# One core of Trainium2: the RWKV-7 state of a head pair stored as 128x64, with its products cut into halves of TensorE

## The diff under test

- `s0` and `stmp` hold only the two 64x64 blocks of a head pair, one above the other, as 128x64.
- In `old_state` the product with `s0` becomes two, one for each head, on 64 partitions each (`lo:hi`), and the two heads' results go to two PSUM banks; `copy_r` reads both banks.
- The state's increment is formed by products with 64 columns of weights each, in the two column halves of TensorE, with 64 columns of data instead of 128.
- `advance` works on 64 columns, and the mask `headones` is no longer needed; the prompt state is written by 2 instructions instead of 4.
- For y, the product with `s0` becomes two of 64 partitions by 64 columns. GpSimd adds the value matrices of the two directions (`mat[..., 3]`) once for each pair, and one product of each head with the sum replaces two.
- `keep_busy` and `old_state` use other PSUM places.

```diff
--- before.py
+++ after.py
@@ -148,10 +148,10 @@
                 last = pe.matmul(token_sums(q)[:, tt:tt + 1], h[:, 4, tt * P:(tt + 1) * P], C("rsel")[:, 0:1], start=True, stop=True)
             return last
 
-        def keep_busy(pe, bank, n):
+        def keep_busy(pe, bank, n, at=0):
 
             for _ in range(n):
-                pe.matmul(ps[:, bank, 0:P], ident, ident, start=True, stop=True)
+                pe.matmul(ps[:, bank, at:at + P], ident, ident, start=True, stop=True)
 
         def V(name, a=0, b=None):
             lo, hi = VEC[name]
@@ -663,7 +663,7 @@
             kp = ca(2, NT, P)
             tokm = ca(NT, 4, P)
             vtok = ca(NT, P)
-            s0 = ca(2, NT, P)
+            s0 = ca(2, NT, HD)
             rs = ca(4, P)
             bon = ca(T)
             lw0 = ca(T)
@@ -674,7 +674,7 @@
             ctr = ca(NT)
             stin = ca(2, HD)
             sout = ca(2, HD)
-            stmp = ca(2, P)
+            stmp = ca(2, HD)
             ecc = ca(2, NT)
             raw, shf, rkv, kk = x[:, 0:2], x[:, 2:4], x[:, 4:7], x[:, 7]
             lw = (lw0, kk)
@@ -831,10 +831,10 @@
 
                         pe.wait_ge(sem("s0_ready"), 1).then_inc(sem("s0_ready"), -1)
                         for q, (z, tt) in enumerate(steps[j]):
-                            pe.matmul(ps[:, bank, q * P:(q + 1) * P], ar[:, z, tt, 0], s0[:, z, tt], start=True, stop=False)
-                            for hh in range(2):
-                                lo, hi = hh * HD, hh * HD + HD
-                                last = pe.matmul(ps[:, bank, q * P + lo:q * P + hi], mat[:, tt, z, hh, 2], vtok[:, tt, lo:hi], start=False, stop=hh == 1)
+                            for hh, (lo, hi) in enumerate(HALF):
+                                pe.matmul(ps[:, bank + hh, q * HD:(q + 1) * HD], ar[lo:hi, z, tt, 0], s0[lo:hi, z, tt], start=True, stop=False)
+                            for hh, (lo, hi) in enumerate(HALF):
+                                last = pe.matmul(ps[:, bank + hh, q * HD:(q + 1) * HD], mat[:, tt, z, hh, 2], vtok[:, tt, lo:hi], start=False, stop=True)
                         last.then_inc(sem("r_ready"), 1)
 
                     def heads(following):
@@ -872,9 +872,10 @@
                                     last = pe.transpose(pair(1)[:, k * P:(k + 1) * P], rkv[:, VV, k * P:(k + 1) * P], ident)
                                 last.then_inc(sem("vtok_ready"), 1)
                         pe.wait_ge(sem("mat_read"), 4).then_inc(sem("mat_read"), -4)
+                        pe.sem_inc(sem("mat_masked"), 1)
                         pe.wait_ge(sem("tok_copied"), 2).then_inc(sem("tok_copied"), -2)
                         pe.wait_ge(sem("vtok_copied"), 1).then_inc(sem("vtok_copied"), -1)
-                        old_state(0, 1)
+                        old_state(0, 0)
 
                         seen = {"x_new": 0, "yw_copied": 0}
 
@@ -968,7 +969,7 @@
 
                         for j, cells in enumerate(steps):
                             if j:
-                                old_state(j, 6)
+                                old_state(j, 5)
                                 if following:
                                     ahead(3 * j)
                                 pe.wait_ge(sem("r_copied"), 1).then_inc(sem("r_copied"), -1)
@@ -980,33 +981,36 @@
                             if following:
                                 ahead(3 * j + 1)
                             if not following or j == 1:
-                                keep_busy(pe, 5, 3)
+                                keep_busy(pe, 5, 3, 3 * P)
                             pe.wait_ge(sem("u_copied"), 1).then_inc(sem("u_copied"), -1)
                             if j == ST - 1:
                                 break
                             if j == 1:
                                 pe.wait_ge(sem("s_read"), 1).then_inc(sem("s_read"), -1)
                             for q, (z, tt) in enumerate(cells):
-                                pe.matmul(ps[:, 4, q * P:(q + 1) * P], tokm[:, tt, 2 + z], vtok[:, tt], start=True, stop=False)
-                                last = pe.matmul(ps[:, 4, q * P:(q + 1) * P], tokm[:, tt, z], us[:, z, tt], start=False, stop=True)
+                                for lo, hi in HALF:
+                                    pe.matmul(ps[lo:hi, 4, q * HD:(q + 1) * HD], tokm[:, tt, 2 + z, lo:hi], vtok[:, tt, lo:hi], start=True, stop=False)
+                                for lo, hi in HALF:
+                                    last = pe.matmul(ps[lo:hi, 4, q * HD:(q + 1) * HD], tokm[:, tt, z, lo:hi], us[:, z, tt, lo:hi], start=False, stop=True)
                             last.then_inc(sem("s_ready"), 1)
                             if not following or j == 1:
-                                keep_busy(pe, 5, 5)
+                                keep_busy(pe, 5, 5, 3 * P)
                             if following:
                                 ahead(3 * j + 2)
 
                         for tt in range(NT):
                             for z in range(2):
-                                last = pe.matmul(pair(3)[:, tt * P:(tt + 1) * P], s0[:, z, tt], ar[:, z, tt, 1], start=z == 0, stop=False)
+                                for lo, hi in HALF:
+                                    last = pe.matmul(pair(3)[lo:hi, tt * P:(tt + 1) * P], s0[lo:hi, z, tt], ar[lo:hi, z, tt, 1], start=z == 0, stop=False)
                             if following and tt == NT - 1:
                                 last.then_inc(sem("ar_read"), 1)
                             for z in range(2):
-                                for hh in range(2):
-                                    lo, hi = hh * HD, hh * HD + HD
+                                for hh, (lo, hi) in enumerate(HALF):
                                     pe.matmul(pair(3)[lo:hi, tt * P:(tt + 1) * P], us[:, z, tt, lo:hi], mat[:, tt, z, hh, 1], start=False, stop=False)
-                                for hh in range(2):
-                                    lo, hi = hh * HD, hh * HD + HD
-                                    last = pe.matmul(pair(3)[lo:hi, tt * P:(tt + 1) * P], vtok[:, tt, lo:hi], mat[:, tt, z, hh, 3], start=False, stop=z == 1)
+                            if tt == 0:
+                                pe.wait_ge(sem("mat_joined"), 1).then_inc(sem("mat_joined"), -1)
+                            for hh, (lo, hi) in enumerate(HALF):
+                                last = pe.matmul(pair(3)[lo:hi, tt * P:(tt + 1) * P], vtok[:, tt, lo:hi], mat[:, tt, 0, hh, 3], start=False, stop=True)
                         last.then_inc(sem("y_ready"), 1)
                         if following:
                             slot_read()
@@ -1110,7 +1114,7 @@
 
                         act.wait_ge(sem("r_ready"), 1).then_inc(sem("r_ready"), -1)
                         n = len(steps[j])
-                        act.activation(rs[:, 0:n], ps[:, bank, 0:n * P].rearrange("p (u n) -> p u n", u=n), ACT.Copy).then_inc(act_done, 1)
+                        act.activation(rs[:, 0:n].rearrange("p u (h v) -> p h u v", h=2), ps[:, bank:bank + 2, 0:n * HD].rearrange("p h (u v) -> p h u v", u=n), ACT.Copy).then_inc(act_done, 1)
                         done("r_copied")
 
                     def copy_gate(*names):
@@ -1144,7 +1148,7 @@
                                 act.wait_ge(sem("vtok_ready"), 1).then_inc(sem("vtok_ready"), -1)
                                 act.activation(vtok.rearrange("p t n -> p (t n)"), pair(1), ACT.Copy).then_inc(act_done, 1)
                                 done("vtok_copied")
-                        copy_r(0, 1)
+                        copy_r(0, 0)
                         for u in range(NZ):
                             g, w = u % NT, 4 * HD if u < NZ - NT else 2 * HD
                             act.wait_ge(sem("yw_ready"), 1).then_inc(sem("yw_ready"), -1)
@@ -1163,7 +1167,7 @@
                             decay_tanh(0, q=2)
                         for j, cells in enumerate(steps):
                             if j:
-                                copy_r(j, 6)
+                                copy_r(j, 5)
                             if following:
                                 if j == 1:
                                     copy_raw(Q)
@@ -1243,6 +1247,10 @@
                         pool.tensor_copy(xx.rearrange("p g z k h n -> p (g z k h) n"), bcast(eye64, 1, NT * 8)).then_inc(pool_done, 1)
                         pool.wait_ge(pool_done, 1).then_inc(pool_done, -1)
                         pool.sem_inc(sem("invT_reset"), 1)
+                        pool.wait_ge(sem("mat_masked"), 1).then_inc(sem("mat_masked"), -1)
+                        pool.tensor_tensor(mat[:, :, 0, :, 3], mat[:, :, 0, :, 3], mat[:, :, 1, :, 3], ALU.add).then_inc(pool_done, 1)
+                        pool.wait_ge(pool_done, 1).then_inc(pool_done, -1)
+                        pool.sem_inc(sem("mat_joined"), 1)
 
                 @block.vector
                 def _(dve):
```

(20 more changed lines are left out.)

## The program it belongs to

```python
def wkv7_scan(r, w, k, v, kk, a, s0):
    def step(S, inp):
        r_t, w_t, k_t, v_t, kk_t, a_t = inp
        s_kk = jnp.einsum('zbhvk,zbhk->zbhv', S, kk_t)
        S = (S * w_t[..., None, :] - s_kk[..., None] * (kk_t * a_t)[..., None, :]
             + v_t[..., :, None] * k_t[..., None, :])
        return S, jnp.einsum('zbhvk,zbhk->zbhv', S, r_t)
    ...
    return jnp.moveaxis(ys, 0, 2), s_fin

# in rwkv7_mixer
    ys, s_fin = wkv7_scan(both(rh), align(heads(decay)), align(k_dir), both(vh), both(kk),
                          align(heads(icl)), jnp.swapaxes(s0.astype(f32), 0, 1))
    y = ys[0] + jnp.flip(ys[1], axis=1)
```

## Baseline

| | |
|---|---|
| time, median of 3 runs | 2606.34 us (2603.56 to 2620.84) |
| span of the profiled execution | 2619.2 us, inside the range of the three runs |
| TensorE matmul busy | 2399.6 us (92%), 19592 records |
| TensorE weight load busy | 1605.9 us (61%) |
| VectorE busy | 1800.3 us (69%) |
| ScalarE busy | 1257.0 us (48%) |
| GpSimd busy | 153.9 us (6%) |
| mean granted TensorE clock | 0.962 |
| the six head pairs | from about 226 us to 972 us of the span |

### Its profile

How to read it: one execution, slowest core, us unless ns; L and a number is a source line. 1 busy time by engine, 2 the same in 40 slices (tenths; PEclk the granted TensorE clock), 3 DMA queues, 4 the chain that set the end, 5 groups by cost and what they waited for, 6 DMA issues and landing times. The chain is left out here.

```text
span 2619.2 us, 51845 instructions
## 1 busy us (share of the span) xinstructions
PE 2399.6 (92%) x19592; PEld 1605.9 (61%) x19592; DVE 1800.3 (69%) x2293; ACT 1257.0 (48%) x1545; POOL 153.9 (6%) x160
## 2 busy tenths in 40 slices
PE   5987999999999889699999999899896999999997
PEld 2435777677776665466666666555454666666665
DVE  2344664756565721699999999469416999999993
ACT  2021323232323210487888888301304888888882
POOL 1000000000000000000000000000000000000000
PEclk8998998999999999899999999999897999999998
DMA  9852010101010011699999999411006999999993
GB/s 363 328 216 104 4 30 3 30 4 30 3 31 3 20 51 41 226 381 384 391 387 387 386 384 386 143 47 65 1 1 234 384 383 389 390 387 387 384 380 91
DMA packets 176368, 539.35 MB, mean 206 GB/s; under 512 B 12417, under 2 KB 48897, under 8 KB 176066
## 3 DMA queue, kind: packets, MB, share of 16 engines
q1 hardware_dynamic: 169666, 514.63, 51.2%
q0 software_dynamic: 6528, 22.29, 3.7%
HBM read 510.29 MB, written 26.61 MB: 205 GB/s over the span
## 5 line engine op out<-in xcount | busy, mean ns | idle before, releaser
L1926 DVE TENSOR_TENSOR wl<-raw,wh 128x1024 fp32r<-128x1024 f32 x768 | 898.0, 1221 | 73.7 <-DVEq L1925 64.9
L1868 ACT ACTIVATE wh<-raw 128x1024 fp32r<-128x1024 f32 x768 | 798.6, 1058 | 229.5 <-ACTq L1867 222.8
L1801 PE MATMUL ps<-wh,xs 128*80 128x512 f32 x3072 | 843.9, 393 | 4.6 <-PEq L1796 4.6
L1801 PEld LDWEIGHTS ps<-wh,xs 128*80 128x80 f32 x3072 | 449.2, 148 | 243.0 <-issue 4.9
L1801 PE MATMUL ps<-wl,xs 128*80 128x512 f32 x1536 | 476.0, 391 | 0.0
L1801 PEld LDWEIGHTS ps<-wl,xs 128*80 128x80 f32 x1536 | 227.1, 148 | 126.9
L1428 DVE COPY_PREDICATED wk<-m,ps 128x512 f32<-128x512 uint8 x180 | 130.8, 732 | 107.7 <-DVEq L1427 107.4
L772 PE MATMUL ps<-h,wk 128*128 128x512 f32 (+1 forms) x576 | 178.4, 451 | 3.1 <-PEq L1035 3.1
L1151 ACT ACTIVATE wk<-ps 128x256 f32<-128x256 f32 (+1 forms) x180 | 65.6, 366 | 199.6 <-ACTq L1150 199.2
L772 PEld LDWEIGHTS ps<-h,wk 128*128 128x128 f32 x576 | 94.8, 194 | 79.2 <-issue 75.8
L2045 PE MATMUL ps<-h,wk 128*128 128x512 f32 (+1 forms) x448 | 123.7, 438 | 3.3 <-PEq L2036 3.3
(11 more groups left out here) (285 smaller groups left out, 2775.1 us busy)
## 6 DMA issues: line engine op xcount, KB each, us to landing
raw<-in_moe_w_gate SPq DMA_DIRECT2D x64, 2048.0 KB, 9.9
raw<-in_moe_w_up SPq DMA_DIRECT2D x64, 2048.0 KB
raw<-in_moe_w_down SPq DMA_DIRECT2D x64, 2048.0 KB, 12.5
wk<-in_mod_w SPq DMA_DIRECT2D x24, 2048.0 KB, 11.0
wk<-in_ev_w_in SPq DMA_DIRECT2D x18, 512.0 KB, 5.2
wk<-in_od_w_in SPq DMA_DIRECT2D x4, 2048.0 KB, 14.8
ysum<-raw SPq DMA_DIRECT2D x10, 512.0 KB, 17.1
hrow<-rows SPq DMA_DIRECT2D x10, 512.0 KB, 5.1
```

What stands on the lines that cost most here:

```text
L1801: last = pe.matmul(ps[0:CAP, b0 + k], lhs[:, xk, c, :], w[:, s, a:b], start=c == 0 and xk == 0 and w is wh, stop=c == KC - 1 and xk == 1)
L1868: act.activation(wh[:, n % SPLIT], raw[:, n // 4 % RAW, n % 4], ACT.Copy).then_inc(sem("high_ready"), 1)
L1926: dve.tensor_tensor(wl[:, n % SPLIT], raw[:, n // 4 % RAW, n % 4], wh[:, n % SPLIT].bitcast(F32), ALU.subtract).then_inc(sem("low_ready"), 1)
```

## Expected

TensorE was taken to bound the state steps, busy 34.60 of 37.00 us. Terms: +18 (old_state) - 3 (increment) - 6 (y) - 1 (VectorE's updates) = +8 us, giving 2614 us, range 2592 to 2636.

## Measured

The kernel now needs 0.84% more time.

The changed kernel takes 2627.88 us (median of 6 runs, 2624.33 to 2638.43); the kernel before takes 2606.91 us in the six runs beside it. The ratio is 1.0084 with a 95% interval of 1.0056 to 1.0112: slower by some 21 us. The spans of the two profiled executions differ by only 4.4 us (2619.2 and 2623.6 us), since the profiled execution before was one of its slower ones. From the first `old_state` of the first pair to y of the last, the stretch in which the changed code runs, the two profiles differ by 12.5 us (719.23 and 731.75 us); behind it, where the code is the same but for y's last products, the profile before is the longer one by 8.8 us. So the loss has to be read stage by stage.

What follows compares the result with a forecast made beforehand.

Steps and rivals of the forecast that it cites:

- The main cause: In old_state, each cell goes into and out of the cut array once: 0.3 us x 10 cells x 6 pairs = +18 us.
- the two heads do overlap: In old_state, if the two heads' products overlap, four records of two cost the same as before.
- strongest way to the slow side: In old_state, heads' weight loads follow one another, +0.22 us in 60 cells; increment saves nothing: 2634 us; over 1% slower 0.13.
- The increment, taken as -3 us: State increment in column halves: at best 0.2 us saved in each of 48 cells; with switches around it, -3 us.
- y, taken as -6 us: In y, joining the directions drops four half records: 0.22 us x 5 chunks x 6 pairs = -6 us.
- VectorE's shorter updates: In the state steps they count only in the last pair: about 0.4 us in each of three steps, some 1 us.
- GpSimd's sum: The sum of the two directions' value matrices is ready long before y; no time counted for it.

## Afterwards

### Why the prediction held, and where its steps missed

The prediction was 2614 us, within 1% of before, from a loss in `old_state` (the product with the old state and the products with the values, ahead of each step) that outweighs small gains elsewhere. The measured 2627.88 us lies inside its range and is slower by 0.84%, more than twice the loss that it summed up. Its main cause was the right one, two of its gains were mis-sized, and one cost, the clock, was not in the sum. That the time stayed within 1% all the same is partly luck: the interval of the measured ratio, 1.0056 to 1.0112, reaches past it.

**The main cause: the product with the old state, cut by partitions.** It is what makes the changed kernel slower. With this part alone put into the kernel before, the time was 1.0100 (1.0052 to 1.0148) of before; with the rest of the change but all products with the state on the full array, in y too, it was 1.0003 (0.9979 to 1.0027). The prediction gave 0.3 us for the way into the cut array and out of it, a round trip, in each of 60 cells (a cell is one chunk of one direction; a pair of heads has ten). The traces show 0.96 us a cell instead of 0.64 to 0.67, which is 0.29 to 0.32 us more. In what follows four cells ran at full clock, with the cut products apart in each cell:

```profile
365.33 0.44 PE L835 MATMUL ps<-wk 64*128 64x64 f32 x4
365.70 0.66 PE L837 MATMUL ps<-wk 128*128 128x64 f32 x4
...
369.16 0.27 PE L900 MATMUL ps<-wk,tables 64*64 64x64 f32 x2
```

They took 369.16 - 365.33 = 3.83 us. With the same 32 records sorted, all cut ones first, they took 369.60 - 366.63 = 2.97 us:

```profile
366.63 1.11 PE L835 MATMUL ps<-wk 64*128 64x64 f32 x16
367.67 2.00 PE L838 MATMUL ps<-wk 128*128 128x64 f32 x16
369.60 0.27 PE L901 MATMUL ps<-wk,tables 64*64 64x64 f32 x2
```

Three round trips fewer make 0.86 us, 0.29 us for each. What is left for a cut record is then about 0.057 us ((2.97 - 0.29 - 16 x 0.111) / 16, with 0.111 us for a full record), half of a full one: the two heads do overlap, as the prediction took it. Its strongest way to the slow side, weight loads of the two heads one after another, did not happen, though the time came near its figure for another reason. That figure was also added up wrongly: 13 us for the weight loads and 3 for the increment on top of 2614 make 2630 us, not 2634, and stay just under 1%. The Trainium skill, TensorEngine Tiling (Array Packing), section Key Properties, says that changing the tiling mode drains the engine and that different tiles can load weights and multiply in parallel. By that rule the trace agrees on both points, with 0.29 us for the round trip and 0.057 us for a record.

**What the sum left out: the clock.** The prediction took every row at full clock. TensorE stands idle for 1.7 us ahead of the first `old_state` of each pair, and behind that wait come four cells with a round trip in each. In the profile before, the granted clock fell to 1.2 GHz there in one pair of six; in the changed kernel in all six. In the third pair of the changed kernel:

```profile
503.93 0.63 PE L835 MATMUL ps<-wk 64*128 64x64 f32 x4 [1.74 <-PEq L832]
...
505.07 0.44 PE L835 MATMUL ps<-wk 64*128 64x64 f32 x4
...
507.46 0.69 PE L835 MATMUL ps<-wk 64*128 64x64 f32 x4
508.08 1.11 PE L837 MATMUL ps<-wk 128*128 128x64 f32 x4
```

The clock falls not in the wait but behind it, in the third cell. Granted clock (fourth entry of the row, behind length, busy time and records):

```profile
503.93:506.00 2.07, 2.07 (x16) 1.00 0.03 8
506.50:512.50 6.00, 5.80 (x114) 0.50 0.01 3
```

The six stretches from this point to 8 us into the inversion sum to 65.75 us before and 77.89 us after. With the wait filled by seven products of the identity they sum to 64.78 us (before) and 70.95 us (after), all but one at full clock throughout. So of the 12.1 us that the change adds here, 70.95 - 64.78 = 6.2 us are the round trips of the cells, and the other 6.0 us come from the clock. The inversion behind it, whose products the change doesn't touch, runs on at half clock. With everything but the cut it took 51.7 to 53.2 us in the three pairs in which the clock had fallen and 49.6 to 50.6 us in the other three. Over all six pairs it took 316.3 us before and 322.8 us in the changed kernel.

In whole kernels, with the wait filled in both, the change still costs 0.51% (13 us): 1.0018 (0.9997 to 1.0039) against 0.9967 (0.9950 to 0.9985). Unfilled it costs 0.84% (22 us). The difference, 0.33% or 9 us, is what the clock at this place added; the intervals of the ratios are as wide as that, so its size is loose, while its place is shown by the rows. All executions, not only the profiled ones, say that the clock was lower: its mean over the whole kernel was 0.9585 in the six runs of the changed kernel and 0.966 in 29 runs of the kernel before; with the wait filled it was 0.966 and 0.970.

The fall is not the work of the cut alone: the kernel with everything but the cut had it in three of six pairs. What lets a particular pair of it fall there and not another wasn't settled. The clock also falls at other places, and not at the same ones in each kernel. In the kernel before it was at half from 427.85 to 435.20 us, and the steps of that pair took 44.57 us instead of 39.8 to 39.9; the changed kernel with the wait filled had two such pairs, at 44.8 and 44.9 us. One profile of a kernel is therefore no measure of the clock's whole cost.

The Trainium skill, TensorE: Matmul & The Clock Gate, Part 1, calls the slow clock the default that activity releases. That agrees with the filled wait, which kept all six first calls of `old_state` at full clock. The stretch at 427.85 us in the kernel before differs from it: matmul records cover all 7.35 us, and the granted clock stays at 0.50.

**The increment, taken as -3 us: mis-sized on TensorE, less so on the path.** In column halves four cells take 1.08 us instead of 1.78, and the two later steps save 0.36 and 0.27 us: 1.3 us a pair, 8 us in six. The prediction doubted that two 64-column weight loads overlap; the rows show eight records a cell in 0.27 us, 0.034 us each. Not all of it shortens the kernel. With the full-array products of before and the new increment, a pair's steps took 39.47 us instead of 39.87, only 0.4 us less; there VectorE's update was split into more instructions, which may cost some of the gain.

**y, taken as -6 us: right on TensorE, but not on the path.** A chunk takes 1.40 us instead of 1.67, 6.95 us instead of 8.30 for a pair. But in the five pairs with a successor, what follows y waits for VectorE, which builds the next pair's features at that time. Kernel before, second pair: first product of y, VectorE's start on the next pair's queries, TensorE's mean of y, and the first `old_state` of the third pair:

```profile
472.42 0.68 PE L1000 MATMUL ps<-wk 128*128 128x128 f32 x4 [0.96 <-PEq L984]
...
480.77 0.83 DVE L1341 TENSOR_TENSOR wk<-x,wk 128x640 f32<-128x640 f32 x1 [0.44 <-DVEq L1479]
...
481.91 1.31 PE L1019 MATMUL ps<-x,cst 128*128 128x512 f32 x4
...
502.81 0.46 PE L834 MATMUL ps<-wk 128*128 128x128 f32 x2 [1.59 <-PEq L832]
```

The same in the changed kernel, up to the first `old_state` at 503.93 us:

```profile
473.13 0.65 PE L1004 MATMUL ps<-wk 64*64 64x128 f32 x8 [0.96 <-PEq L985]
...
481.83 0.82 DVE L1349 TENSOR_TENSOR wk<-x,wk 128x640 f32<-128x640 f32 x1 [0.44 <-DVEq L1483]
...
482.81 1.32 PE L1023 MATMUL ps<-x,cst 128*128 128x512 f32 x4 [1.37 <-PEq L1021]
```

VectorE pauses 0.44 us in both, so it did not wait for TensorE's y even before, and from its start on the queries to the next `old_state` it is 22.0 and 22.1 us. TensorE, done earlier, now waits 1.37 us ahead of the mean of y. From y to the next `old_state` it is 30.39 us before and 30.80 us after.

In the other four pairs this stretch took 30.44 or 30.45 us after. Before, it took 30.65 us in the fifth pair and 31.37 to 31.41 us in the first, third and fourth. In those three the granted clock had fallen at the start of y (0.54 from 338.00 to 341.50 us), and there VectorE did wait for TensorE. So at full clock y's shorter form gives nothing in these pairs; all five together are 2.6 us shorter (155.2 to 152.6 us), for falls of the clock that the changed kernel's profile doesn't have there. The gain is real in the last pair, about 1.4 us. The prediction had counted it six times.

**VectorE's shorter updates and GpSimd's sum.** VectorE's update fell from 1.2 to 0.9 us (0.42 and 0.62 us of work to 0.29 and 0.42), and counts at most in the last pair, as said. There a step at full clock, from the product with the inverse to the next, took 6.60 us instead of 6.91, with the longer `old_state` in it, and the four steps 23.54 us instead of 25.97, some 1 us of it a fall of the clock in the profile before. GpSimd's sum takes 2.89 us behind the masks and is done at least 80 us ahead of y in every pair; it costs nothing.

**Added up at full clock** the traces give, for each pair with a successor, 3.83 - 2.79 = +1.0 us for the first `old_state`, +0.66 us for the steps (39.87 to 40.53 us from the first product with the inverse to y) and about 0 for y; for the last pair +1.0, some -1.4 in the steps and -1.4 for y. That is some 7 us, near the 8 that was predicted, by terms that missed in opposite ways. The other 14 of the 21 us are put down to the clock by subtraction alone; the filled waits show 9 of them, and the gap between the two figures lies within what the intervals leave open.

### What to carry to other kernels

Count the changes between the full array and one cut by partitions, not only the columns: here a round trip cost 0.29 us, more than the cut saved, and sorting the products of a call, cut ones first, took back 12 to 15 us with the same instructions. Before counting a gain on the bounding engine, look at what the next stage waits for: at full clock y's 1.35 us a pair went into a wait for VectorE. And where TensorE waits ahead of a loosely filled stretch, read the granted clock by stretch: filling that 1.7 us wait was worth 0.33% (0.15 to 0.50%) even to the kernel before.

### What the runs showed of the hardware

- A column-cut increment with 64x64 results ran at 0.034 us a record, against 0.111 us for a full record with 128 columns of weights. That is less than half, so the work of the two column halves must have overlapped.
- Two row-cut products next to each other, from different lines, ran without any gap: where L781 and L835 of the changed kernel, both 64 partitions, met at 321.95 us, no 0.1 to 0.2 us were lost, and records of both lines stood interleaved.
- The clock fell in the same stretch in one, three, five or six pairs of six, in kernels that differ by about a microsecond of work in it, and in none of the first calls of old_state once the wait ahead was filled.
- A full clock did not follow from dense work: in the kernel before, the granted clock was 0.50 from 427.85 to 435.20 us, with matmul records over the whole 7.35 us.
- A fall in the first `old_state` cost more behind it than in it: 1.0 us there, and 2 to 3 us in the inversion that followed (51.7 to 53.2 us in three pairs with the fall, 49.6 to 50.6 us in three without, all in one execution).
